# FFN up half token-major: own tokens stationary, weights moving in products of rounded halves

## The edit

The up half is made token-major: the core's 128 tokens of the scaled input are split into ht_hi and ht_lo and are stationary, and the up weights move, 512 columns at a time (4 tiles; the last group has 2 tiles, 256 columns), in three products of halves. A group takes 4 slots, each with two of the 8 row blocks (the last: 2 slots, four each). The 22 up slots are split as the out slots are, the rounded half by ACT and the rest by DVE: five before the loop and a sixth just ahead of it, then one per tile for tiles 0 to 15, beside the out slots (one per tile for tiles 2 to 15, two for tiles 16 and 17, one for 18 to 21). ACT scales each group with the tokens' own 1/rms (up_tok), PE turns it back in blocks of 128x128, and DVE multiplies from PSUM by silu, now behind the splits in the loop's order. The four slots of group 0 come ahead of gate 0, the others four tiles ahead of their gate.

```diff
+UP_LEAD = 4
+UP_GROUPS = [(g, 4 if g < FF_TILES // 4 else FF_TILES % 4) for g in range((FF_TILES + 3) // 4)]
...
+ORDER += [("up", i) for i in range(UP_LEAD)]
 for _t in range(FF_TILES + OUT_LAG):
     if _t < FF_TILES:
-        ORDER += [("gate", _t), ("up", _t)]
+        ORDER.append(("gate", _t))
+    if _t + UP_LEAD < FF_TILES:
+        ORDER.append(("up", _t + UP_LEAD))
     if _t >= OUT_LAG:
         ORDER.append(("out", _t - OUT_LAG))
...
-SPLIT_KINDS = ("xr", "gk", "k", "xk", "xt", "xv", "out")
+SPLIT_KINDS = ("xr", "gk", "k", "xk", "xt", "xv", "up", "out")
...
-WARM_UP = 16
+WARM_UP = 20
...
-    return "act" if ORDER[n][0] in ("xk", "out") else "pool"
+    return "act" if ORDER[n][0] in ("xk", "up", "out") else "pool"
...
+def ffn_splits(t):
+
+    outs = [] if t < 2 else [t - 2] if t < 16 else [2 * t - 18, 2 * t - 17] if t < 18 else [t]
+    return [("out", i) for i in outs if i < FF_TILES] + ([("up", t + 6)] if 0 <= t < FF_TILES - 6 else [])
...
-            def up_tile(t):
-                n = SLOT["up", t]
+            def up_slot(i):
+
+                n, g = SLOT["up", i], i // 4
+                tiles = UP_GROUPS[g][1]
                 ready(n)
-                if t >= 2:
-
-                    pe.wait_ge(s_ue, t - 1)
-                project(ps[:, UP_BANK + t % 2, 0:OWN], n, lambda k: ht[:, k, HALO:]).then_inc(s_uu, 1)
+                if i % 4 == 0 and g >= 2:
+
+                    pe.wait_ge(s_ukept, g - 1)
+                count, width = KT // tiles, tiles * P
+                for c in range(count):
+                    k = i % 4 * count + c
+                    if g == 0:
+                        pe.wait_ge(s_htl, k + 1)
+                    cs = slice(c * width, (c + 1) * width)
+                    for p, (h, w) in enumerate(((ht_hi, w_hi), (ht_hi, w_lo), (ht_lo, w_hi))):
+                        mm = pe.matmul(ps[:, UP_BANK + g % 2, 0:width], h[:, k, :], w[:, SPLIT_AT[n] % SPLIT, cs],
+                                       start=(k == 0 and p == 0), stop=(k == KT - 1 and p == 2))
+                mm.then_inc(s_uu, 1)
+
+            def turn_up(g):
+
+                pe.wait_ge(s_ukept, g + 1)
+                if g >= 2:
+
+                    pe.wait_ge(s_f, 4 * (g - 1))
+                for i in range(UP_GROUPS[g][1]):
+                    mm = pe.transpose(ps[:, 6 + g % 2, i * P:(i + 1) * P], up_tok[g % 2][:, i * P:(i + 1) * P],
+                                      ident[:, :])
+                mm.then_inc(s_uturn, 1)
...
+            for i in range(UP_LEAD):
+                up_slot(i)
+                if i == 1:
+                    squares_summed(1, XO_SUM)
+                    pe.matmul(ps[:, 6, 0:1], own_acc[:, HALO:], ones[:, 0:1], start=True, stop=True).then_inc(s_nss, 1)
             for t in range(FF_TILES + OUT_LAG):
                 if t < FF_TILES:
                     gate_tile(t)
-                    up_tile(t)
+                if t + UP_LEAD < FF_TILES:
+                    up_slot(t + UP_LEAD)
+                if t % 4 == 0 and t < FF_TILES:
                     if t == 0:
-                        squares_summed(1, XO_SUM)
+                        pe.wait_ge(s_nstd, 3)
+                    turn_up(t // 4)
...
+            for i in range(5):
+                round_slot("up", i)
             for t in range(KT):
                 x_tile(t, KT, "g_ffn")
+                act.activation(ht_hi[:, t, :], x1[:, t, HALO:], ACT.Identity, scale=col("g_ffn", t)).then_inc(s_hth, 1)
             norm(1, XO_SUM)
+            act.wait_ge(s_nss, 3)
+            act.activation(tok_rec[:, :], ps[:, 6, 0:1], ACT.Sqrt, scale=1.0 / D, bias=eps[:, 0:1]).then_inc(s_nstd, 1)
+            round_slot("up", 5)
             load_table(ACT.Silu)
 
             for t in range(FF_TILES):
+                if t % 4 == 0:
+                    g, tiles = UP_GROUPS[t // 4]
+                    act.wait_ge(s_uu, 4 * g + tiles)
+                    act.wait_ge(s_trec, 1)
+                    if g >= 2:
+                        act.wait_ge(s_uturn, g - 1)
+                    act.activation(up_tok[g % 2][:, 0:tiles * P], ps[:, UP_BANK + g % 2, 0:tiles * P], ACT.Identity,
+                                   scale=tok_rec[:, :]).then_inc(s_ukept, 1)
                 act.wait_ge(s_gue, t + 1)
                 act.activation(conv[t % 2][:, :], gate[t % 2][:, HALO:], ACT.Identity,
                                scale=col("conv_ffn_w", 3 * t + 2), bias=col("conv_ffn_b", t)).then_inc(s_cv0, 1)
-                if t == FF_TILES - 1:
-                    round_out(t - 1)
                 act.wait_ge(s_cv, t + 1)
                 act.activation(conv[t % 2][:, :], conv[t % 2][:, :], ACT.Silu).then_inc(s_sl, 1)
-                if t:
-                    round_out(t if t == FF_TILES - 1 else t - 1)
+                for kind, i in ffn_splits(t):
+                    round_slot(kind, i)
                 act.wait_ge(s_f, t + 1)
...
+            def rest_input(k):
+
+                dve.wait_ge(s_hth, k + 1)
+                dve.tensor_tensor(ht_lo[:, k, :], ht[:, k, HALO:], ht_hi[:, k, :].bitcast(F32),
+                                  ALU.subtract).then_inc(s_htl, 1)
+
             for t in range(KT):
                 x_tile(t, KT, 4 + t % 4)
+                if t < 5:
+                    rest_of("up", t)
                 if t >= 2:
                     add_square(1, t - 1)
+                if t:
+                    rest_input(t - 1)
             add_square(1, KT - 1)
+            rest_input(KT - 1)
             norm(1)
+            dve.wait_ge(s_nstd, 3)
+            dve.reciprocal(tok_rec[:, :], tok_rec[:, :]).then_inc(s_trec, 1)
+            rest_of("up", 5)
 
             def f_rest(t):
                 dve.wait_ge(s_fhi, t + 1)
@@ -1626,19 +1700,14 @@
                 step.settle()
                 dve.scalar_tensor_tensor(c[:, :], g[:, 0:OWN], col("conv_ffn_w", 3 * t), c[:, :],
                                          ALU.mult, ALU.add).then_inc(s_cv, 1)
-                if t == FF_TILES - 1:
-                    rest_of("out", t - 1)
-                dve.wait_ge(s_uu, t + 1)
-                dve.tensor_tensor(f[:, :], ps[:, UP_BANK + t % 2, 0:OWN], own_rstd[:, HALO:],
-                                  ALU.mult).then_inc(s_ue, 1)
-                dve.wait_ge(s_ue, t + 1)
+                for kind, i in ffn_splits(t):
+                    rest_of(kind, i)
+                dve.wait_ge(s_uturn, t // 4 + 1)
                 dve.wait_ge(s_sl, t + 1)
-                dve.tensor_tensor(f[:, :], f[:, :], c[:, :], ALU.mult).then_inc(s_f, 1)
-                if 0 < t < FF_TILES - 1:
-                    rest_of("out", t - 1)
+                dve.tensor_tensor(f[:, :], ps[:, 6 + t // 4 % 2, t % 4 * P:(t % 4 + 1) * P], c[:, :],
+                                  ALU.mult).then_inc(s_f, 1)
                 dve.wait_ge(s_f, t + 1)
                 f_rest(t)
-            rest_of("out", FF_TILES - 1)
```

More of the change, by code:

```diff
@@ L127, in hi_by @@
 def hi_by(n):
-    return "act" if ORDER[n][0] in ("xk", "out") else "pool"
+    return "act" if ORDER[n][0] in ("xk", "up", "out") else "pool"
 def lo_by(n):
-    return "dve" if ORDER[n][0] in ("xk", "out") else "pool"
+    return "dve" if ORDER[n][0] in ("xk", "up", "out") else "pool"
+def ffn_splits(t):
+    outs = [] if t < 2 else [t - 2] if t < 16 else [2 * t - 18, 2 * t - 17] if t < 18 else [t]
+    return [("out", i) for i in outs if i < FF_TILES] + ([("up", t + 6)] if 0 <= t < FF_TILES - 6 else [])
 HI_COUNT = {n: sum(hi_by(m) == hi_by(n) for m in SPLIT_SLOTS if m <= n) for n in SPLIT_SLOTS}
@@ L240, in build @@
         f_lo = [at(f"f_lo{i}", [P, OWN], F32R, R1 + 6 * KIB + 512 * i) for i in range(4)]
+        ht_hi = at("ht_hi", [P, KT, OWN], F32R, R1 + 16 * KIB)
+        ht_lo = at("ht_lo", [P, KT, OWN], F32R, R1 + 20 * KIB)
+        up_tok = [at(f"up_tok{i}", [P, HALF], F32, R1 + 24 * KIB + 2 * KIB * i) for i in range(2)]
         y_out = at("y_out", [P, D], F32, A_HI)
@@ L275, in build @@
         y_rec = at("y_rec", [P, 2], F32, LATE + KIB + 224)
+        tok_rec = at("tok_rec", [P, 1], F32, LATE + KIB + 256)
         def col(name, i=0):
@@ L352, in build @@
         s_at, s_ate = sem("att_full"), sem("att_ready")
-        s_gue, s_ue = sem("gate_scaled"), sem("up_scaled")
+        s_gue, s_trec = sem("gate_scaled"), sem("token_rstd_ready")
+        s_hth, s_htl = sem("ffn_input_hi"), sem("ffn_input_split")
+        s_ukept, s_uturn = sem("up_group_kept"), sem("up_group_turned")
         s_uu = sem("up_full")
@@ L1030, in load_table, with round_slot @@
                 step(act.activation(table[:, :], eps[:, :], function))
-            def round_out(t):
-                n = SLOT["out", t]
+            def round_slot(kind, t):
+                n = SLOT[kind, t]
                 i = SPLIT_AT[n]
@@ L1672, in wide, with up_slots @@
         return w.reshape(4, 2, P, n, HALF).transpose(3, 0, 2, 1, 4).reshape(4 * n, P, 2 * HALF)
+    def up_slots(w):
+        parts = []
+        for g, tiles in UP_GROUPS:
```

(5 more changed lines are left out.)

## The program it belongs to

```python
D_MODEL, D_FF, FFN_CONV_W = 1024, 2816, 3
...
    hf = _rmsnorm(x, g_ffn[l])
    gate, up = jnp.split(hf @ w_ffn_in[l], 2, axis=-1)
    gate = _causal_dwconv(gate, conv_ffn_w[l], conv_ffn_b[l])
    f = (jax.nn.silu(gate.astype(jnp.float32)) * up.astype(jnp.float32)).astype(x.dtype)
    x = x + f @ w_ffn_out[l]

return _rmsnorm(x, g_final)
```

## Baseline

| | us |
|---|---|
| median time of 3 runs | 386.21 |
| the profiled execution, its own time | 385.0 |
| its span on the slowest core | 383.3 |
| PE busy (share of the span) | 372.9 (97%) |
| DVE busy, ACT busy | 229.2 (60%), 178.8 (47%) |
| 300 to 320 us: PE, DVE, ACT busy of 20.00 | 20.00, 12.27, 7.82 |
| the same stretch: DMA share, GB/s, granted PE clock | 0.97, 323, 1.00 |
| PE, xo and first FFN products (L533, 160 records), start and length | 251.81, 17.89 |
| PE, turning 10 probability blocks of 128x128 (L932, 10 records) | 1.09 |
| DVE, first gate eviction (L1620) starts | 271.64 |
| ACT, rounded half of one slot (L1039), mean | 1.042 |
| DVE, rest of one slot (L1256), mean | 1.225 |
| DVE, product of up and silu (L1636), mean | 0.291 |
| ACT, f_hi (L1232), mean | 0.295 |
| PE, last part of the out product (L1003, 9 records), start and length | 375.58, 2.35 |

### One profiled run, no edit

How to read it: one execution, slowest core, us unless ns; L and a number is a source line. 1 busy time by engine, 2 the same in 40 slices (tenths; PEclk the granted TensorE clock), 3 DMA queues, 4 the chain that set the end, 5 groups by cost and what they waited for, 6 DMA issues and landing times.

```text
span 383.3 us, 6626 instructions; the slowest of 8 cores (378.7 to 383.3 us)
## 1 busy us (share of the span) xinstructions
PE 372.9 (97%) x2646; PEld 332.0 (87%) x2646; DVE 229.2 (60%) x416; ACT 178.8 (47%) x293; POOL 97.1 (25%) x77
## 2 busy tenths in 40 slices
PE   7999999999999999999999999999999999999994
PEld 6788967667788999999898897899999999999992
DVE  3599698998889973125256114132476666566563
ACT  3894559869778424313131304123544433444444
POOL 3799086000300029920019592000000000000000
PEclk9998799999999999999999999999999999999998
DMA  7995331500072935301999999529878999999201
GB/s 196 332 313 196 97 124 58 218 0 2 11 243 96 348 127 174 104 0 43 324 293 334 345 342 316 202 90 296 289 265 283 309 327 307 324 319 319 115 0 55
DMA packets 22670, 77.99 MB, mean 203 GB/s; under 512 B 2672, under 2 KB 3696, under 8 KB 22512
## 3 DMA queue, kind: packets, MB, share of 16 engines
q1 hardware_dynamic: 22064, 76.52, 60.3%
q10 hardware_dynamic: 576, 1.05, 1.1%
HBM read 77.04 MB, written 0.52 MB: 202 GB/s over the span
## 4 chain that ended last, share of the span: by engine, by line
PE 71%; DVE 10%; DMA 6%; ACT 4%; POOL 4%; issue 3%; SPq 2%; POOLq 0%; DVEq 0%; ACTq 0%
PE ps L533 31%; PE ps L543 7%; PE ps L989 7%; PE ps L740 6%; PE ps L689 4%; PE ps L887 4%; DMA raw_gla<-wstream 3%; DMA x<-xT 3%; POOL w_lo L449 2%; DVE squares L1289 2%; PE ps L638 2%; PE ps L574 2%; DVE w_lo L1256 1%; POOL w_hi L444 1%; DVE bsum L1415 1%
## 5 line engine op out<-in xcount | busy, mean ns | idle before, releaser
L444 POOL TENSOR_SCALAR w_hi<-raw_own 128x1024 fp32r<-128x1024 f32 x13 | 15.2, 1167 | 84.7 <-DVE lev L1465 38.0
L533 PE MATMUL ps<-ht,raw_h 128*128 128x130 f32 (+1 forms) x288 | 33.8, 275 | 0.0
L533 PEld LDWEIGHTS ps<-ht,raw_h 128*128 128x128 f32 x288 | 33.3, 191 | 0.3
L533 PEld LDWEIGHTS ps<-ht,raw_own 128*128 128x128 f32 x272 | 31.9, 191 | 0.7
L533 PE MATMUL ps<-ht,raw_own 128*128 128x130 f32 (+1 forms) x272 | 32.2, 275 | 0.0
L533 PEld LDWEIGHTS ps<-ht,raw_gla 128*128 128x128 f32 x272 | 31.4, 191 | 0.5
L533 PE MATMUL ps<-ht,raw_gla 128*128 128x128 f32 (+1 forms) x272 | 31.5, 275 | 0.0
L1220 ACT ACTIVATE conv<-gate,par 128x128 f32<-128x128 f32 x22 | 10.9, 494 | 41.0 <-DVE gate L1620 40.9
L449 POOL TENSOR_TENSOR w_lo<-raw_own,w_hi 128x1024 fp32r<-128x1024 f32 x12 | 28.6, 2381 | 1.0
L1256 DVE TENSOR_TENSOR w_lo<-raw_own,w_hi 128x1024 fp32r<-128x1024 f32 x16 | 19.4, 1224 | 4.3 <-ACT w_hi L1039 4.3
L533 PEld LDWEIGHTS ps<-h_own,raw_own 128*128 128x128 f32 x160 | 19.7, 200 | 1.7 <-issue 1.6
(11 more groups left out here) (273 smaller groups left out, 915.8 us busy)
## 6 DMA issues: line engine op xcount, KB each, us to landing
raw_own<-wstream SPq DMA_DIRECT2D x54, 512.0 KB, 5.9
raw_gla<-wstream SPq DMA_DIRECT2D x39, 512.0 KB, 6.6
raw_h<-wstream SPq DMA_DIRECT2D x32, 512.0 KB, 6.2
x<-xT SPq DMA_DIRECT2D x7, 512.0 KB, 10.4
raw_own<-xtok SPq DMA_DIRECT2D x7, 512.0 KB, 4.4
mem_raw<-memT SPq DMA_DIRECT2D x1, 1024.0 KB, 6.5
x<-xown SPq DMA_DIRECT2D x1, 520.0 KB, 5.4
x<-xT SPq DMA_DIRECT2D x2, 256.0 KB, 6.6
```

What stands on the lines that cost most here:

```text
L444: pool.tensor_scalar(w_hi[:, i % SPLIT, :], raw(n)[:, :], 1.0, 1.0, ALU.mult, ALU.mult).then_inc(s_hi["pool"], 1)
L533: mm = pe.matmul(out, w[:, k * P:(k + 1) * P], rhs(k), start=(i == 0), stop=(i == KT - 1))
```

## Measured

New time over old: 1.0763, so slower.

The changed kernel takes 415.1 us (median of 4 runs) against 386.11 us before: a ratio of 1.0763, with a 95% interval of 1.0737 to 1.079. That is 29.0 us more; the spans of the profiled executions, 412.7 and 383.3 us, differ by 29.4 us.

The account below looks back on a forecast made before the run. The serial round of DVE and ACT was taken as the bound: 128 us of tiles from a start near 274.3 put the last f_lo at about 402, 26 us later than before, with the same tail: 412.5 us, range 407 to 418.

Parts of the forecast that it names:

- PE as the limit before: FFN before the change: PE runs without a gap, 3.57 us gate and up plus 1.39 us out, 4.96 us a tile.
- Its new work: PE per FFN tile after the change: 1.79 + 1.39 + 0.11 + 1.39, about 4.7 us; some 6 us gained if PE stayed the limit.
- The serial round: DVE and ACT per FFN tile: 6.1 us for 16 tiles with two splits, 5.0 us for six others, 128 us in all.
- The loop's late start: Ahead of the FFN loop: four up slots and gate 0 end near 274.3 us, against 271.6 for the first gate eviction before.
- the same tail would follow: End of the kernel: f_lo of the last tile comes 26 us later, about 402 against 375.6, with an unchanged tail behind it.
- PE would wait in every tile: FFN loop: PE, needing 4.7 us a tile, waits in every tile for the longer round of DVE and ACT.
- Room on the DMA: Weight slots in the FFN: DMA has room, as slots are asked for more slowly; no size given.
- PE as the limit would have meant 380 us: FFN loop: splits run beside the conv chain, not in series, so PE stays the limit, 380 us; chance of faster 0.03.

## Afterwards

### Why the prediction was right, and what it left out

The main cause: the change made PE's share of a tile smaller and the serial round of DVE and ACT longer, and the longer one sets the pace. Each tile goes gate eviction, ACT conv, two DVE convs, silu, rounded half, rest, and in the changed kernel a second rest, then the product with silu, f_hi and f_lo. That round measured 6.13 us with two splits, where PE needed 4.96 us before. The 21 rounds between the first and the last gate eviction took 124.9 us in place of 98.5, and these 26.4 us are nine tenths of the 29.4 us by which the span grew. With the product alone put back ahead of the rests the kernel took 395.3 us in place of 415.1; with 16 of the rests also cut from 1024 to 128 columns it took 384.0 us, 0.3% under the kernel before. By the ratios to the kernel before, measured beside each, the order of the product was worth 18.8 us, and shortening the rests a further 11.9 us, at which PE led again.

Step by step:

- PE as the limit before, at 4.96 us a tile: right. Its new work, forecast as 4.7 us a tile: right, 4.55 us and 0.44 us for a turn every fourth tile, where PE was again the limit.
- The serial round, forecast as 6.1 us with two splits and 5.0 us with one: right, 6.13 and 4.99 us. The terms added to the round of 4.25 us before were the second rest (1.22 us, overlapping its neighbour by 0.1), the product (0.28 us) and the wait for f_hi (0.45 us). The Trainium skill, in "VectorE: DVE Perf Modes", section "The TRN2 errata", gives an fp32 tensor_tensor of N columns (N + 151)/0.96 ns; for 1024 columns that is an estimate of 1224 ns, and the means of the rests here, 1221 and 1223 ns, agree.
- The loop's late start, forecast at 274.3 us for the first gate eviction: measured 273.7, against 271.6 before. Right in kind: four up slots now come ahead of gate 0.
- That the same tail would follow, and that PE would wait in every tile: wrong. PE's idle time came in ten lumps, 22.8 us in all, up to 5.6 us in front of a group's turn, since ACT scales the group only after the tile before it is done. In one such case PE stood for 3.6 us and was then granted 0.50, 1.2 GHz; six out products took 2.56 us in place of 1.39, and the round grew from 6.13 to 6.67 us. Behind the longest wait the last round grew from 4.99 to 6.26 us. Over the loop this cost 1.9 us, and the last part of the out product took 3.51 us in place of 2.35. This was the missing term, about 3 us, and with the loop's start 0.6 us sooner than forecast it makes up the 2.6 us from 412.5 to 415.1.
- Room on the DMA: right. No FFN product of the changed kernel waited for its slot, nor did one with the shortened rests, where the stream ran at 342 GB/s.
- That PE as the limit would have meant 380 us: too good by 4 us. Where the round was shortened so far that PE led again, the kernel took 384.0 us. The four tiles at the end have no up product, so PE has 3.2 us of work in each, and the round, 4.26 us with one split, leads there: about 4 x 1.1 us of PE's gain can't be used. The two tiles ahead of them, whose two rests were both whole, took 5.40 us against PE's 4.55. PE waited 5.1 us there in all, against 0.3 before. This kernel also leaves out part of the rests; a whole kernel that reaches it was not tried.

That PE's lower clock is not the main cause is also shown directly: with extra products put into PE's idle time, in ten rounds at a granted clock of 1.00, PE was busy 56.92 of 58.00 us and all but one of the rounds (6.31) stayed at 6.13 and 4.99 us, 58.1 us in all against 59.2 in the changed kernel. What stays open is the time of that whole kernel at 1.00: it was run only on a chip that granted 0.81 over the earlier rounds, and took 450.3 us there, against 432.21 of the kernel before.

### What to carry to other kernels

Moving work off a full engine pays only as far as the next serial round is shorter, and busy shares don't show that round: DVE was 61% busy and ACT 50% when together they set the pace. Walk one iteration across the engines in program order, add durations and handoffs, and compare it with the full engine's time. When adding work to such a round, put what another engine waits for (here the product) into the gap in which its own engine waits (1.33 us here), and the long, independent operation behind it: in this kernel the same instructions in another order were worth 18.8 us.

### What was not expected of the hardware

A kernel that is slowed by other engines pays a second time on PE, as the wait costs it its clock: its granted clock was 0.50 behind a wait of 3.6 us and 1.00 again some products later, and such waits cost the kernel about 3 us. With the waits filled by extra products it stayed 1.00. And a lower clock moves PE alone: at 0.81 granted, PE's up, gate and out products of a tile took 5.29 us in place of 4.55 at 1.00, while the round of DVE and ACT, with the product ahead of the rests, took 5.40 us there and 5.39 at 1.00. A change that takes work off PE and gives it to DVE and ACT is therefore judged at the clock at which it will run.
